# Expert down weights loaded from ScalarE's DMA queue, up weights from SyncE's

**Profiler page.** The page is one execution under the profiler, slowest core; times in us unless marked ns, Lnnn a source line. Parts: engine busy times, 40 slices in busy tenths (PEclk is TensorE's granted clock), DMA queues, the critical chain, the costliest instruction groups (busy, mean ns, idle before and its releaser), DMA issues. The chain is left out here.

```text
span 2061.4 us, 28890 instructions
## 1 busy us (share of the span) xinstructions
PE 1809.6 (88%) x11542; PEld 1110.1 (54%) x11542; DVE 771.9 (37%) x1399; ACT 510.0 (25%) x791; POOL 134.7 (7%) x112
## 2 busy tenths in 40 slices
PE   7886799998889888988898779889997998979996
PEld 5663333333333333333333348868996776838996
DVE  7823311101110111011101245746554556446554
ACT  4522001111111111111111026425441313105442
POOL 4420400000000000000000000000000105100000
PEclk9998799999999999999999989999998999989998
DMA  7314799999999999999999545347523332107530
GB/s 268 125 41 154 314 430 428 428 428 428 427 428 427 428 428 428 428 428 428 428 428 428 209 188 201 121 152 266 214 103 103 107 102 83 43 32 295 192 134 32
DMA packets 98080, 554.12 MB, mean 269 GB/s; under 512 B 17201, under 2 KB 19250, under 8 KB 72578
## 3 DMA queue, kind: packets, MB, share of 16 engines
q1 hardware_dynamic: 98018, 553.26, 66.2%
HBM read 551.15 MB, written 2.10 MB: 268 GB/s over the span
## 5 line engine op out<-in xcount | busy, mean ns | idle before, releaser
L1168 PE MATMUL banks<-ring,xsT 128*64 128x512 f32 x2048 | 458.3, 597 | 43.4 <-DMA ring<-in_w_up 42.5
L1168 PEld LDWEIGHTS banks<-ring,xsT 128*64 128x64 f32 x2048 | 143.1, 137 | 352.5 <-issue 266.0
L1267 DVE TENSOR_SCALAR glu<-banks 128x512 f32<-128x512 f32 x32 | 22.1, 692 | 663.1 <-PE banks L1175 663.1
L1204 PE MATMUL banks<-ring,hT 128*64 128x512 f32 x1024 | 228.5, 599 | 22.0 <-ACT hT L1223 22.0
L1204 PEld LDWEIGHTS banks<-ring,hT 128*64 128x64 f32 x1024 | 71.1, 137 | 157.3 <-issue 129.2
L1705 PE MATMUL banks<-f_xT_hi,f_w_hi 128*128 128x256 f32 x512 | 146.5, 286 | 9.3 <-ACTq L1749 9.3
L1705 PE MATMUL banks<-f_xT_lo,f_w_hi 128*128 128x256 f32 x512 | 146.4, 286 | 0.0
L1705 PE MATMUL banks<-f_xT_hi,f_w_lo 128*128 128x256 f32 x512 | 146.4, 286 | 0.0
L1219 ACT ACTIVATE sig<-glu 128x512 f32<-128x512 f32 x32 | 20.1, 629 | 479.9 <-DVE glu L1267 479.9
L221 PE MATMUL banks<-w_arena 128*128 128x256 f32 (+2 forms) x432 | 128.1, 461 | 11.1 <-DVE w_arena L2488 7.6
L221 PEld LDWEIGHTS banks<-w_arena 128*128 128x128 f32 (+1 forms) x432 | 82.3, 194 | 54.7 <-issue 40.9
(11 more groups left out here) (386 smaller groups left out, 2639.3 us busy)
## 6 DMA issues: line engine op xcount, KB each, us to landing
ring<-in_w_up SPq DMA_DIRECT2D x128, 2048.0 KB, 24.8
ring<-in_w_down SPq DMA_DIRECT2D x64, 2048.0 KB, 20.4
ring<-in_ffn_w SPq DMA_DIRECT2D x32, 2048.0 KB, 8.1
ring<-in_sgu_in SPq DMA_DIRECT2D x8, 2048.0 KB, 7.7
m_raw<-in_w_in SPq DMA_DIRECT2D x7, 2048.0 KB, 8.4
w_arena<-in_w_rkv SPq DMA_DIRECT2D x6, 2048.0 KB, 12.9
ring<-in_sgu_out SPq DMA_DIRECT2D x4, 2048.0 KB, 8.1
m_raw<-in_w_out SPq DMA_DIRECT2D x2, 2048.0 KB, 7.9
```

The costliest lines, as they stand in the source:

```text
L1168: ins = nc.tensor.matmul(c.banks[CAP * h:CAP * (h + 1), bank, :], xsT[:, k, :], up_slot[k // 2][:, o:o + BANK], start=k == 0, stop=False)
L1204: ins = nc.tensor.matmul(c.banks[CAP * h:CAP * (h + 1), DOWN, :], hT[:, at:at + CAP], down_slot[half][:, o:o + BANK], start=k == 0, stop=k ...
L1267: v.tensor_scalar(glu[:, :], c.banks[:, GLU, :], LIMIT, None, ALU.min).then_inc(glu_ready, 1)
```

**Timings so far.**

- median of 3 runs: 2066.3 us (2063.72 to 2067.71)
- profiled execution: 2063.13 us
- its span, first to last instruction: 2061.4 us
- TensorE matmul busy: 1809.6 us, 88% of the span
- VectorE, ScalarE busy: 771.9 us, 510.0 us
- loop over the experts: about 224 to 1157 us of the span

**Computes.**

```python
def expert_block(args):
    xb, e = args
    hgu = xb @ w_up_gate[e] + b_up_gate[e]
    x_glu = jnp.minimum(hgu[:, :D_EXPERT], SWIGLU_LIMIT)
    x_lin = jnp.clip(hgu[:, D_EXPERT:], -SWIGLU_LIMIT, SWIGLU_LIMIT)
    hact = x_glu * jax.nn.sigmoid(SWIGLU_ALPHA * x_glu) * (x_lin + 1.0)
    return hact @ w_down[e] + b_down[e]
```

**Change tried.** The two down loads leave SyncE's loop. ScalarE issues them in its own DMA queue: down 0 after `hT`, as soon as `down_used` counts the first down piece, and down 1 after `y`. ScalarE's loop runs one pass less, and its last pass stands behind the loop without the loads. For the loads ScalarE reads the next expert's number from the list. Expert 0's weights are still all issued by SyncE in the block before. TensorE's and VectorE's instructions stay as they are.

```diff
@@ -1110,9 +1110,6 @@
                     for q in range(UPS):
                         sp.wait_ge(up_used, i * UPS + (q + 1 - UPS))
                         load_up(sp, e, q)
-                    for h in range(DOWNS):
-                        sp.wait_ge(down_used, i * DOWNS + (h + 1 - DOWNS))
-                        load_down(sp, e, h)
 
             @block.gpsimd
             def _(pool):
@@ -1214,15 +1211,26 @@
                 items = count(act)
                 for s in (spreadT_ready, hT_ready, y_ready):
                     act.nop().then_inc(s, 1)
-                with act.Fori(0, items) as i:
+
+                def item(i, last):
                     act.wait_ge(glu_ready, i + 1)
                     nc.scalar.activation(sig[:, :], glu[:, :], ACT.Sigmoid, scale=ALPHA).then_inc(sig_ready, 1)
                     act.wait_ge(spread_turned, i + 2)
                     nc.scalar.activation(spreadT[:, :], c.banks[:, DOWN, 0:T], ACT.Copy).then_inc(spreadT_ready, 1)
                     act.wait_ge(h_turned, i + 1)
                     nc.scalar.activation(hT[:, :], c.banks[:, TURN, :], ACT.Copy).then_inc(hT_ready, 1)
+                    if not last:
+                        after = listed_at(act, i + (EXPERT_AT + 1), E - 1)
+                        act.wait_ge(down_used, i * DOWNS + 1)
+                        load_down(act, after, 0)
                     act.wait_ge(down_used, i * DOWNS + DOWNS)
                     nc.scalar.activation(y[:, :], c.banks[:, DOWN, :], ACT.Copy).then_inc(y_ready, 1)
+                    if not last:
+                        load_down(act, after, 1)
+
+                with act.Fori(0, items - 1) as i:
+                    item(i, False)
+                item(items - 1, True)
 
             @block.vector
             def _(dve):
```

**Forecast.** The prediction took DMA bytes at 428 GB/s to bound the loop; issue changes counted 0 us and the changed byte order +6.65, so 2066.3 + 6.65 = 2073.0 us, range 2065 to 2078.

**Outcome.** The edit hardly moved the run time (+0.28%).

The changed kernel takes 2074.17 us in the median of 8 runs, the kernel before 2067.86 us beside it; the ratio is 1.0028 with a 95% interval of 1.0017 to 1.0039. One of the eight runs took 2215.31 us at a lower granted clock (0.819, the others 0.95) and is left out of the ratio; without it the median is 2073.66 us. The change is thus 5.8 us slower (3.5 to 8.1), where 6.65 us were forecast. The profiled execution took 2070.57 us.

What follows compares the result with a forecast made beforehand.

Steps and rivals of the forecast that it cites:

- What bounds the loop: Expert loop: bytes at 428 GB/s set the 29.43 us pass; its end depends on bytes behind the last up 3.
- SyncE's and ScalarE's parts at 0 us: Loop issue: SyncE losing two waits and loads, and ScalarE issuing two loads, each change the time by 0 us.
- Equal turns: Loop's DMA: two weight queues share bytes equally, leaving 3.15 of 9.8 us behind the last up 3; +6.65 us, chance 0.58.
- Order of issue: Rival on the loop's DMA: pieces still land in the order of their issue, 0 us, 2066.3 us; chance 0.19.
- a higher and a lower rate: Rivals on loop DMA: second queue raises rate (434 GB/s: 2060.6 us, chance 0.08) or switching lowers it (0.5%: 2077.4, chance 0.05).
- The size: Loop's end: the last up 3 lands 3.15 instead of 9.8 us before the bytes end, +6.65 us.
- Three fast passes and a swing: Loop: fast passes fall from six to three, then long and short ones alternate; the loss becomes 5.5 to 7.8 us.
- the end of the bytes: Loop's end: the bytes still finish at about 1146 us, since bytes and rate don't change.
- The clock: Rival on TensorE in the loop: two clock falls in each pass make it the bound, 30.6 us a pass, 2106; chance 0.06.
- my signs of being wrong: Loop: down pieces landing after 20 us, rate above 431 or below 427, mean pass not 29.4, clock falling in many passes.

Runs made afterwards that it cites:

- down 1 only: Against the changed kernel, down 0's load goes back to SyncE behind up 3, down 1 stays on ScalarE; ratio 1.0015 to the kernel before (+3.1 us).
- second trace: The changed kernel itself, unmodified, timed and traced again; ratio 1.0027 to the kernel before (+5.6 us).
- last four experts back: Against the changed kernel, SyncE again issues the down pieces of experts 28 to 31 behind their up pieces; ratio 0.9994 to the kernel before (-1.2 us).
- two queues in the order of need: Against the changed kernel, SyncE loads up 0, up 2, down 0 and ScalarE up 1, up 3, down 1; ratio 1.0015 to the kernel before (+3.1 us).
- the last expert alone: Against the changed kernel, only the last expert's down pieces stay in ScalarE's queue, the others return to SyncE; ratio 1.0041 to the kernel before (+8.5 us).

**Why the prediction was right.**

*What bounds the loop* was right. With two queues, one queue on another engine, or loads in another order, it is 428 GB/s in the middle as long as loads are asked for in time, and the time differs by what lies behind the last up 3 ("down 1 only", whose last pass waits for no load, is the exception).

*SyncE's and ScalarE's parts at 0 us* were right. ScalarE issues a load in 0.34 us in the median, where SyncE's 0.33 had been taken, and one queue on ScalarE costs nothing with three times the loads.

*Equal turns* were right and are now seen: 52.5% and 48.7% while both queues have work. Order of issue, the likeliest rival, is out, and so are a higher and a lower rate. What the turns cost is seen in the bytes behind the last up 3. From 1143.8 us, when its own bytes are in, to 1149 the changed kernel's queue view has

```profile
q10 hardware_dynamic: 108, 1.51, 68.2%
```

These 1.51 MB take 3.5 us at 4.90 us a piece, where 3.15 were forecast and 9.8 lay there before. So 6.3 us of down bytes went ahead, and up 3 is 6.5 us later. In the second trace 1.82 MB follow from 1146.8 us on, which is 4.25 us: 5.55 went ahead, and up 3 is 5.8 later.

The Trainium skill (DMA: Bandwidth & Descriptors, Queues, rings and completion order) has the engines take turns between the rows; the shares of 52.5% and 48.7% agree. The same Trainium skill page (Issuing engines are not separate DMA queues) is borne out where it denies a gain. That nothing else changes, as I had read it for the rival, the 5.8 us contradict.

*The size*, 6.65 us, came out as 6.5 and 5.8 us in the two traces and 5.8 and 5.6 by the clock of the runs. The term is a little too large: I gave the queues 13.3 us to share, with 2.2 us for an unloaded load. The landing view of the changed kernel, down pieces from 410 to 1000 us, has 13.6 us at the least:

```profile
DMA to landing us min/median/max: 13.6/17.0/20.4
```

Two pieces of 4.90 us are 9.8, so at equal turns 3.8 and not 2.2 us lie around the bytes of a down piece, and the down queue has that much less time to get ahead. Most of it lies ahead of the first byte. In the queue view from the issue of down 0 at 511.48 to 514.5 us SyncE's queue stands alone:

```profile
q1 hardware_dynamic: 78, 1.28, 99.4%
```

So for 3 us after its issue no byte of the down piece moves; why is not shown. By the same working, (15.52 - 3.8) / 2 gives 5.9 us, an estimate made after the fact.

*Three fast passes and a swing* were right, and so is the end of the bytes. The swing is within the 5.5 to 7.8 us.

*The clock* was the weakest step. I took one wait of 2.78 us with a steady clock as a reason against it. In the changed kernel it falls after a wait of 2.47 us (1144.82); and after two waits of 2.58 us it stayed up once (497.58) and fell once (556.43), so the length of the wait alone doesn't decide it. A clock that falls in many passes was among my signs of being wrong, and it came: eight passes against one before, though not two falls in each, as that rival wanted. In mid-loop this is hidden, as I had worked out from rows 11: "last four experts back" runs through the same passes for most of the loop and ends as fast as before. Where it meets the last pass it is paid: 1.5 us in the first trace, nothing in the second.

**What to carry to other kernels.**

Where a stream of loads was the bound, at 428 GB/s here, a second queue added no rate; it took turns with the first, and so let bytes that are needed late go ahead of bytes that are needed now. Keep such loads in one queue in the order of need: here no order tried was faster, and two queues in the order of need still lost 3.1 us. In such a loop count what the last compute step has behind it in the stream: an order that is harmless in each pass is paid once, at the loop's end, and here the last expert alone cost as much as all.

**What the runs showed that I had not expected.**

A clock that falls after a wait turns a short stall into a longer one: 5.14 for 3.65 us after 2.47 us of waiting, 5.58 for 3.65 after 5.59. Waits gathered into one place went with more falls than waits spread out (0.50 and 1.26 in rows 5): the clock fell in eight passes of the changed kernel, in one of the kernel before, and in two with one queue on ScalarE. The middle's mean clock shows little of it, 0.99 against 1.00 and 0.99; where waits reached over 5 us, it is 0.95. No run changes the waits alone, so this is what the traces go together with, not a shown cause.

The second queue's load also starts late: 3 us without a byte after its issue, while the first queue is full.
